# The inner 32x32 blocks of a triangular inversion by forward substitution on VectorE instead of four doubling levels on TensorE, with the work around it rearranged

## What was changed

The four inner levels go. ScalarE copies the 64 diagonal blocks of 32x32 side by side, each twice (`a_twice`); products with the identity on TensorE put one block into each partition (two partitions share a block, one for its even and one for its odd columns); VectorE solves all of them by forward substitution in 31 steps of a product and a subtraction; TensorE brings the columns back. Levels 4 and 5 stay, as 0 and 1. Around it: the value convolutions on VectorE stand before the substitution, the value tokens are made by TensorE and ScalarE before it, GpSimd zeroes and masks `ws` and no longer waits for two value convolutions, the gMLP's norm and product, the queries, the memory's norm, branch c, branch a and its layer norm move to other places, gate o is streamed before the projection of branch a, and places are lent at other units.

```diff
@@ -42,7 +42,7 @@
 
 RING = 8
 SLABS = [("kv", 8), ("conv", 8), ("pool_vg", 8), ("q", 4), ("u_dgate", 8), ("gate_p", 8), ("gate_c", 8),
-         ("gate_a", 8), ("proj_p", 4), ("proj_c", 4), ("proj_a", 4), ("gate_o", 8), ("proj_o", 4),
+         ("gate_a", 8), ("proj_p", 4), ("proj_c", 4), ("gate_o", 8), ("proj_a", 4), ("proj_o", 4),
          ("out", 8), ("xq", 8), ("xk", 8), ("xv", 8), ("xo", 8), ("w1", 32), ("w2", 32)]
 FIRST = {}
...
@@ -61,15 +61,15 @@
 
 
 LENT = [(RING + end("kv"), end("gate_o") - 1),
-        (RING + 4 + end("gate_a", 6), end("xk", 4) - 1),
-        (RING + 1 + end("gate_a", 2), None),
-        (RING + 2 + end("gate_a", 4), None),
-        (RING + 3 + end("gate_a", 6), None),
+        (RING + 1 + end("pool_vg"), end("xk", 4) - 1),
+        (RING + 2 + end("gate_c"), None),
+        (RING + 3 + end("gate_c"), None),
+        (RING + 4 + end("proj_c"), None),
         (RING + 5 + end("proj_c"), None),
-        (RING + 6 + end("proj_a"), None),
-        (RING + 7 + end("proj_a"), None),
-        (RING + 8 + end("gate_o"), None), (RING + 9 + end("gate_o"), None),
-        (RING + 10 + end("gate_o"), None)]
+        (RING + 6 + end("gate_o", 4), None),
+        (RING + 7 + end("gate_o", 4), None),
+        (RING + 8 + end("proj_a"), None), (RING + 9 + end("proj_a"), None),
+        (RING + 10 + end("proj_a"), None)]
 PLACES = RING + len(LENT)
...
@@ -180,8 +185,8 @@
         vn = vnew[:, :, :].rearrange("p h t -> p (h t)")
         late_ring = sb("late_ring", [P, 3, 2 * D])
 
-        places = ([ring[:, n, :] for n in range(RING)] + [mem_buf[:, 1, :], buf[:, 0, :], rows[:, 8:8 + 2 * D]]
-                  + [buf[:, n, :] for n in (6, 4, 2, 5, 3)] + [late_ring[:, n, :] for n in range(3)])
+        places = ([ring[:, n, :] for n in range(RING)] + [mem_buf[:, 1, :], buf[:, 0, :], buf[:, 6, :], buf[:, 4, :], rows[:, 8:8 + 2 * D]]
+                  + [buf[:, n, :] for n in (2, 5, 3)] + [late_ring[:, n, :] for n in range(3)])
...
@@ -252,6 +246,8 @@
         v_z = feats(5)
 
         x_c, y_c = (buf[:, 4, n * HALF:(n + 1) * HALF].rearrange("p (h c t) -> p h c t", h=HEADS, c=NC) for n in range(2))
+        solved = buf[:, 4, HALF:D].rearrange("p (r k) -> p r k", k=16)
+        prod = buf[:, 4, D:D + HALF]
...
@@ -305,8 +301,8 @@
                     sp.dma_start(ring[:, 0, 0:D], wall[0][:, 0:D]).then_inc(part_in, 16)
                     sp.dma_start(ring[:, 0, D:2 * D], wall[0][:, D:2 * D]).then_inc(raw_in[0], 16)
 
-            lent_free = [(unit_done, end("kv")), (s["v_t"], HEADS), (s["mem_ready"], 2),
-                         (s["lv_t"], 24), (s["lv_p"], 24), (s["s_mm"], 2 * (NC - 1)),
+            lent_free = [(unit_done, end("kv")), (s["v_t"], HEADS), (s["lv_t"], 2 * HEADS), (s["lv_p"], 2 * HEADS),
+                         (s["mem_ready"], 2), (s["s_mm"], 2 * (NC - 1)),
                          (s["u_mm"], 2 * NC), (s["u_mm"], 2 * NC)] + [(s["branch_tr"], NTH["o_t"])] * 3
...
@@ -530,10 +526,41 @@
                     t.transpose(own_part(ps[:, bank, :], j), src[:, j * P:(j + 1) * P], ident)
                 return t.transpose(hist_part(ps[:, bank, :]), src[:, 2 * P:3 * P], ident)
 
+            def block_diagonals(part):
+
+                for col in range(16 * part, 16 * part + 16):
+                    for q in range(4):
+                        at = slice(32 * q, 32 * q + 32)
+                        ins = t.matmul(ps[at, 4 + part, col % 16 * 32:(col % 16 + 1) * 32], a_twice[at, col, :], ident[at, at],
+                                       start=True, stop=True)
+                ins.then_inc(s["diag_t"], 1)
+
+            def solved_back():
+
+                pe.wait_ge(s["solved"], 1)
+                pe.wait_ge(s["v_tok"], HEADS)
+                for k in range(16):
+                    for q in range(4):
+                        at = slice(32 * q, 32 * q + 32)
+                        ins = t.matmul(ps[at, 6, k * 32:(k + 1) * 32], solved[at, :, k], ident[at, at], start=True, stop=True)
+                ins.then_inc(s["diag_t"], 1)
+
+            def value_tokens():
+
+                pe.wait_ge(s["v_silu"], HEADS)
+                pe.wait_ge(s["a_diag"], HEADS + 2)
+                for h in range(HEADS):
+                    transposes(4 + h, v_feat[:, h, :], NC).then_inc(s["v_t"], 1)
+
             pe.wait_ge(s["kv_taken"], 8)
-            pool_vg(range(0, 4))
+            pool_vg(range(0, 2))
             with_history(0, a_tok).then_inc(s["branch_tr"], 1)
-            pool_vg(range(4, KT))
+            pe.wait_ge(s["a_diag"], HEADS)
+            block_diagonals(0)
+            pool_vg(range(2, 5))
+            block_diagonals(1)
+            pool_vg(range(5, KT))
+            value_tokens()
 
             def q_own():
...
                     ins = t.matmul(ps[0:64, 3, g * P:(g + 1) * P], ws[:, g * OWN:(g + 1) * OWN], vn[:, g * P:(g + 1) * P],
                                    start=True, stop=True)
@@ -606,82 +634,63 @@
 
             def a_normed():
                 pe.wait_ge(s["a_norm"], 1)
-                transposes(2, a_tok, 4, width=OWN, part=slice(0, 64)).then_inc(s["branch_tr"], 1)
+                transposes(7, a_tok, 4, width=OWN, at=2 * P, part=slice(0, 64)).then_inc(s["branch_tr"], 1)
 
             gate_p = lambda kts: gate(0, "gate_p", kts)
...
+            def level_products(lv, n):
+
                 for h in range(HEADS):
-                    if lv == 0:
-                        pe.wait_ge(s["x0"], 1)
-                    elif lv == 5:
-                        pe.wait_ge(s["x_q64"], 4 + h + 1)
-                    else:
-                        pe.wait_ge(s["lv_y"], lv * 4 - 4 + h + 1)
+                    pe.wait_ge(*((s["x_q64"], 4 + h + 1) if lv else (s["x0"], 1)))
                     for c in range(NC):
-                        for first, second in level_tiles(lv):
-                            right = y_m[second, h, c, second] if lv == 5 else y_c[second, h, c, :]
-                            ins = t.matmul(ps[first, 4 + h, c * w:(c + 1) * w], a_m[second, h, c, first],
-                                           right_half(right, n) if n < 32 else right, start=True, stop=True)
+                        for first, second in halves_of(n):
+                            right = y_m[second, h, c, second] if lv else y_c[second, h, c, :]
+                            ins = t.matmul(ps[first, 4 + h, c * n:(c + 1) * n], a_m[second, h, c, first], right, start=True, stop=True)
                     ins.then_inc(s["lv_t"], 1)
-                fill(lv, 1)
+
+            def level_corrections(lv, n):
+
                 for h in range(HEADS):
                     pe.wait_ge(s["lv_masked"], lv * 4 + h + 1)
-                    if 0 < lv < 5:
-                        pe.wait_ge(s["lv_x"], lv * 4 - 4 + h + 1)
                     for c in range(NC):
-                        for first, _ in level_tiles(lv):
-                            left_side = x_q64[first, h, c, :] if lv == 5 else x_c[first, h, c, :]
-                            ins = t.matmul(ps[first, 4 + h, 256 + c * w:256 + (c + 1) * w], left_side, level_t[first, h, c, 0:w],
+                        for first, _ in halves_of(n):
+                            left_side = x_q64[first, h, c, :] if lv else x_c[first, h, c, :]
+                            ins = t.matmul(ps[first, 4 + h, 256 + c * n:256 + (c + 1) * n], left_side, level_t[first, h, c, 0:n],
                                            start=True, stop=True)
                     ins.then_inc(s["lv_p"], 1)
+
+            def quarters_back():
+
+                pe.wait_ge(s["x_q64"], 4)
+                for h in range(HEADS):
+                    pe.wait_ge(s["lv_y"], h + 1)
+                    for c in range(NC):
+                        ins = t.transpose(ps[0:64, 4 + h, c * 64:(c + 1) * 64], y_m[0:64, h, c, 0:64], ident[0:64, 0:64])
+                    ins.then_inc(s["x_q64_t"], 1)
+
+            q_own()
+            q_history()
+            pool_sums()
+            u_dgate(range(0, KT))
+            gate_p([0, 1, 2])
+            pool_weights()
+            solved_back()
+            gate_p([3, 4])
+            level_products(0, 32)
+            gate_p([5, 6, 7])
+            q_features()
+            level_corrections(0, 32)
+            gate_c([0, 1, 2])
+            quarters_back()
+            mix()
+            gate_c([3])
+            level_products(1, 64)
+            gate_c([4, 5])
+            level_corrections(1, 64)
+            gate_c([6, 7])
+            q_norms()
 
...
+            new_values(0)
+            gate_a([0, 1, 2])
+            state_update(0)
+            gate_a([3, 4])
+            state_keys(1)
+            gate_a([5, 6])
+            new_values(1)
+            gate_a([7])
+            attn_products()
+            c_features()
+            state_update(1)
+            proj_p([0, 1])
+            state_keys(2)
+            proj_p([2, 3])
+            new_values(2)
+            proj_c([0, 1])
+            state_update(2)
+            proj_c([2, 3])
```

(147 more changed lines are left out.)

189 lines of the change are left out of this document (40 added, 149 removed).

## The program it belongs to

```python
a = jnp.where(strict, jnp.einsum('bnhid,bnhjd->bnhij', kb, k) * decay, 0.0)
rhs = jnp.concatenate([v * beta[..., None], kb * jnp.exp(gam)[..., None]], axis=-1)
sol = lax.linalg.triangular_solve(a + jnp.eye(C, dtype=f32), rhs, left_side=True,
                                  lower=True, unit_diagonal=True)
u, w = sol[..., :Dv], sol[..., Dv:]
...
def step(state, xs):
    u_n, w_n, attn_n, qd_n, kd_n, gl_n = xs
    v_new = u_n - jnp.einsum('bhck,bhkv->bhcv', w_n, state)
    o_n = (jnp.einsum('bhck,bhkv->bhcv', qd_n, state)
           + jnp.einsum('bhij,bhjv->bhiv', attn_n, v_new))
    state = (state * jnp.exp(gl_n)[..., None, None]
             + jnp.einsum('bhck,bhcv->bhkv', kd_n, v_new))
    return state, o_n
...
vg = layernorm(vg, gm_ln_g, gm_ln_b)
mixed = jnp.einsum('gts,bnsgc->bntgc', ws, vc) + gm_bs.T[:, :, None]
c = u * mixed.reshape(B, S, GM_W)
```

## Baseline

| | |
|---|---|
| time, median of 2 runs | 369.32 us (366.94 to 371.7) |
| the profiled execution, its own time | 371.12 us |
| span of its slowest core (core 1) | 369.1 us; the eight cores 353.1 to 369.1 us |
| mean granted clock of core 1 | 0.897 |
| TensorE busy | 330.2 us (89%), 2879 matmul records |
| VectorE, ScalarE, GpSimd busy | 140.9, 105.5, 47.6 us |
| DMA | 105.20 MB, mean 285 GB/s |
| chain that ended last | PE 80%, DMA 12%, issue 4%, DVE 2%, ACT 2% |

### Profiler output for the unedited kernel

The page is one execution under the profiler, slowest core; times in us unless marked ns, Lnnn a source line. Parts: engine busy times, 40 slices in busy tenths (PEclk is TensorE's granted clock), DMA queues, the critical chain, the costliest instruction groups (busy, mean ns, idle before and its releaser), DMA issues.

```text
span 369.1 us, 6612 instructions; the slowest of 8 cores (353.1 to 369.1 us)
## 1 busy us (share of the span) xinstructions
PE 330.2 (89%) x2879; PEld 177.5 (48%) x2879; DVE 140.9 (38%) x330; ACT 105.5 (29%) x202; POOL 47.6 (13%) x67
## 2 busy tenths in 40 slices
PE   0799999999987979699999999998999999999664
PEld 0488888465563445255656454223756333333111
DVE  0777986365145855582536341100322011000002
ACT  1773191560413216172202034112322021110001
POOL 0000000010006999860000000000000000000000
PEclk9999999999987758678888888888889999999998
DMA  7999991699979948679999899999999999999991
GB/s 165 327 323 278 265 322 63 165 320 336 324 279 296 257 146 254 190 244 277 337 327 297 256 295 325 330 344 336 336 336 333 336 336 321 347 334 323 350 320 52
DMA packets 16013, 105.20 MB, mean 285 GB/s; under 512 B 1904, under 2 KB 2416, under 8 KB 3952
## 3 DMA queue, kind: packets, MB, share of 16 engines
q1 hardware_dynamic: 14832, 101.57, 86.4%
q10 hardware_dynamic: 1152, 3.22, 2.9%
HBM read 104.51 MB, written 0.26 MB: 284 GB/s over the span
## 4 chain that ended last, share of the span: by engine, by line
PE 80%; DMA 12%; issue 4%; DVE 2%; ACT 2%; SPq 0%; DVEq 0%; ACTq 0%
PE ps L362 33%; DMA late_ring<-wall 9%; PE ps L398 4%; PE ps L401 4%; PE ps L406 4%; PE ps L476 4%; PE ps L355 4%; DMA ring<-wall 3%; PE ps L671 3%; PE ps L682 3%; PE ps L484 3%; PE ps L801 2%; PE ps L827 2%; PE ps L521 2%; PE ps L834 2%
## 5 line engine op out<-in xcount | busy, mean ns | idle before, releaser
L362 PE MATMUL ps<-ring,h_last 128*64 128x512 f32 x136 | 44.4, 759 | 0.0
L398 PE MATMUL ps<-x_hi,w_hi 128*128 128x512 f32 x64 | 26.4, 413 | 11.6 <-ACT w_hi L928 11.6
L362 PE MATMUL ps<-ring,lhs 128*64 128x512 f32 x104 | 26.2, 645 | 0.4 <-DVE lhs L1542 0.4
L401 PE MATMUL ps<-x_lo,w_hi 128*128 128x512 f32 x64 | 26.0, 406 | 0.0
L918 POOL TENSOR_TENSOR tap_tmp<-a_feat,cols 128x256 f32<-128x256 f32 x31 | 20.4, 659 | 36.1 <-DVE buf L1230 33.8
L920 POOL TENSOR_TENSOR a_conv<-tap_tmp,a_conv 128x256 f32<-128x256 f32 x30 | 24.6, 819 | 2.4
L1535 DVE TENSOR_TENSOR resid<-resid,ps 128x256 f32<-128x256 f32 x6 | 2.2, 416 | 52.1 <-PE ps L362 52.1
L1230 DVE SCALAR_TENSOR_TENSOR buf<-buf,cols 128x509 f32<-128x509 f32 (+2 forms) x24 | 19.7, 819 | 0.9
L362 PEld LDWEIGHTS ps<-ring,h_last 128*64 128x64 f32 x136 | 11.2, 163 | 18.0 <-issue 17.6
L398 PEld LDWEIGHTS ps<-x_hi,w_hi 128*128 128x128 f32 x64 | 12.5, 195 | 14.9 <-ACT w_hi L928 12.3
L406 PE MATMUL ps<-x_hi,w_lo 128*128 128x512 f32 x64 | 16.0, 394 | 0.0
(11 more groups left out here) (294 smaller groups left out, 515.2 us busy)
## 6 DMA issues: line engine op xcount, KB each, us to landing
ring<-wall SPq DMA_DIRECT2D x58, 1024.0 KB, 14.0
buf<-wall SPq DMA_DIRECT2D x18, 1024.0 KB, 20.4
late_ring<-wall SPq DMA_DIRECT2D x9, 1024.0 KB, 23.0
rows<-wall SPq DMA_DIRECT2D x4, 1024.0 KB, 19.3
mem_buf<-wall SPq DMA_DIRECT2D x3, 1024.0 KB, 8.0
buf<-x_t SPq DMA_DIRECT2D x4, 512.0 KB, 11.7
ring<-wall SPq DMA_DIRECT2D x4, 512.0 KB, 20.1
rows<-rows_d ACTq DMA_DIRECT2D x1, 1088.0 KB, 14.2
```

The lines of the kernel that those rows point to most:

```text
L362: ins = t.matmul(ps[e * 64:e * 64 + 64, bank, :], left, w[:, e * HALF:(e + 1) * HALF], start=first, stop=last)
L398: t.matmul(ps[:, n % HEADS, :], w, x_hi[:, k, :], start=k == 0, stop=False)
L401: t.matmul(ps[:, n % HEADS, :], w, x_lo[:, k, :], start=False, stop=False)
```

## Measured

The kernel now needs 2.6% less time.

| | before | after |
|---|---|---|
| time, median | 371.04 us (10 runs) | 357.82 us (11 runs) |
| lowest run | 364.32 us | 356.22 us |
| ratio after to before | | 0.9743, 95% interval 0.9689 to 0.9797 |
| span of the slowest core in the profile | 369.1 us (core 1) | 357.2 us (core 2) |
| all eight cores in the profile | 353.1 to 369.1 us | 348.4 to 357.2 us |

The kernel became faster: by 13.2 us between the medians, by 2.6% by the ratio. In some executions of either kernel the cores of a die are granted a lower clock and take some per cent longer; the ratios and their intervals leave such executions out.

A forecast was written before the change was run, and what follows sets the result against it. TensorE was taken to bound the inversion stage, the weights' stream what follows. A net 12 to 17 us off at the recurrence's end and about 16 us of idle stream gave 369.3 - 13 = 356 us, range 346 to 366 us.

The forecast's parts named there:

- 12 to 17 us less on TensorE's path: Inversion stage: net saving forecast at the end of the recurrence, from inner levels removed, batches and waits added, a wait gone.
- Eight batches at about 23 us by the chain: Inner levels of the inversion: removing eight steps of 64 products takes about 23 us out of TensorE's chain.
- Three new batches at 4 to 8 us: Around the substitution: 64 products each, diagonal blocks out twice, solved ones back; 1.3 us each, 4 us at an issue gap.
- 3 us for closer waits around ScalarE's copies: Around the value tokens and in the late branch a: closer waits for ScalarE's copies may cost 3 us.
- 3 us back from TensorE's wait for VectorE near 196 us: Near 196 us: TensorE's 3 us wait for VectorE's branch and layer-norm work goes away.
- The substitution at 14 to 17 us, hidden behind 25 us of TensorE's work: VectorE: 62 dependent small operations, 14 to 17 us, hidden by TensorE's queries, gates and value transposes, about 25 us.
- Afterwards the stream sets the pace and gives back its idle share, about 16 us, of which 13 us come through: Weights' stream, 90 to 230 us: idle shares of 2.0, 5.5, 6.8 and 1.5 us; end some 13 us earlier.
- The strongest way to the other side: Substitution slowed by GpSimd's convolution beyond 35 us, TensorE standing 25 us, end near 378 us; slower by over 2%: 0.06.
- The rival, that the earlier places and new orders are the gain: Products-put-back run: new places, orders and earlier value work gain it, products free; 356 to 360 us, DMA share unchanged.

## Looking back

### Why the prediction was right

**The main cause.** The kernel became faster because TensorE no longer runs the eight batches of 64 small products of the four inner levels, with the idle stretches among them for which the profile shows no releaser ("issue"). In the kernel before they kept it from taking slabs of weights, so that places came free late: the queue that requests the weights waited 132 to 151 us for TensorE's slab products on the eight cores, 101 to 126 us in the kernel after, and 98 to 105 us with the levels left out. The weights' stream, which sets the end, ran at 231 GB/s between 110 and 165 us in the kernel before and at 324 GB/s in the kernel after. With these levels alone left out of the kernel before, on TensorE and VectorE, the time fell from 363.8 to 343.4 us, 20.4 us. The change as a whole took 13.2 us between the medians (371.04 to 357.82 us) and some 10 us by the ratio (0.9743, 0.9689 to 0.9797), so what it puts in the levels' place gives back 7 to 11 us of the 20.4, as far as different chips can be set against each other.

**The clock's part.** The levels cost more than their own time. Between 110 and 165 us the granted clock was 0.73 to 0.92 on the eight cores of the kernel before and 1.00 on all eight with the levels left out. A slab record of 128x512 took 788 ns at 0.73, 652 ns at 0.92 and 600 ns at 1.00. By busy time over records (29.9 us for 90, 29.4 us for 110, 20.8 us for 88) slower slabs held TensorE, as an estimate, some 9 us in that stretch on the slowest core and 3 us on the core with the highest clock. This was no term of the forecast. How much of the 20.4 us comes by the clock and how much by the batches and their gaps was not separated.

**The forecast.** It was 356 us, in 346 to 366 us, from 12 to 17 us less on TensorE's path and 13 us at the end. The result and the main mechanism came as forecast: fewer small products on TensorE, then the stream at its pace. That 13.2 us were measured where 13 were forecast is partly luck, since terms were missing on both sides: the clock's part on one, a hole in the stream on the other. The terms for TensorE's path do not add up to their sum either: 23 us off, 4 to 8 us and 3 us on, and another 3 us off is 15 to 19 us, not 12 to 17. The steps fared differently.

- *Eight batches at about 23 us by the chain.* Supported. The chain of the slowest core has 12.0 us of these products and 11.6 us of "issue" among them, and leaving the levels out gave 20.4 us at the end. The end is another quantity than TensorE's path, and the clock has a part in it. On the eight cores of the kernel before, TensorE sat idle 7 to 10 us in front of these products with no releaser but "issue".
- *Three new batches at 4 to 8 us.* Right: the diagonal blocks out 3.2 us and the solved ones back 2.0 us of work, 5.2 us, and no gap of "issue" above 0.2 us fell on them.
- *3 us for closer waits around ScalarE's copies.* Mis-sized, in what it left out. ScalarE's sixteen copies took 0.64 us each, 10.2 us, and TensorE stood 5.1 us for them. More than that, from 85 to 115 us TensorE has few slabs to take: it waits, runs the two batches, and makes the value tokens. The stream moved 181 GB/s between 90 and 110 us instead of 302, 2.4 MB or 7 us of it. This hole was not in the sum. It is of the size of the difference between 20 and 13 us; that it is the reason was not shown, as no run closed it. It isn't the copies alone: without them, reading the matrices directly, the kernel took 358.7 us beside 359.4 us. The batches then ran into issue gaps of 2.6 to 3.8 us, and the stream still moved only 186 GB/s.
- *3 us back from TensorE's wait for VectorE near 196 us.* Not borne out. The 3 us were VectorE's stretch of the chain; TensorE had other work during it and was busy 19.2 of the 20 us between 185 and 205 us. In the kernel after it was busy 18.6 us there, with a wait of 1.4 us for ScalarE. So there was next to nothing to get back.
- *The substitution at 14 to 17 us, hidden behind 25 us of TensorE's work.* The size missed, the consequence held. The forecast's sum had no term for GpSimd, which stood only among its risks. The substitution took 28.6 us: its operations took 0.19 to 0.30 us before GpSimd's convolution began and mostly 0.66 to 0.78 us beside it. With the convolution held back until the blocks were solved the same 62 operations took 15.9 us, and the kernel was no faster (360.7 us; the kernel before on that chip 363.8 us, the kernel after on others 357.8 and 359.4 us). So it was hidden, but with nothing to spare: TensorE stood 0 to 2.6 us for it, by core. Of the Trainium skill, the page "SBUF — State Buffer", section "SBUF: two separate sides", says that a VectorE operation with two inputs in SBUF and GpSimd's reads exclude each other for a whole instruction; both operations of a step are of that kind, and the two traces agree, 28.6 against 15.9 us.
- *Afterwards the stream sets the pace and gives back its idle share, about 16 us, of which 13 us come through.* The mechanism was right. In the kernel after the DMA share between 110 and 165 us was 0.99 to 1.00 on all eight cores. With half of the products of w1 left out, 13.7 us less busy time of TensorE, the time stayed (359.0 beside 359.4 us). The size came out by partly other numbers. The share between 110 and 165 us rose from 0.78 to 0.99, 12 us, but between 90 and 110 us it fell from 0.90 to 0.55, 7 us. Some of the rest is a higher rate at the same share of 1.00: 335 against 308 GB/s between 165 and 185 us. Between 185 and 205 us the stream moved less, 270 against 311 GB/s, at a share of 0.83; then more, 327 against 290 up to 230 us. Over 90 to 230 us the stream moved 298 against 274 GB/s, 3.4 MB, or 10 us at 336 to 341 GB/s, of the 11.9 us between the two spans. Why the rate at a share of 1.00 differs was not tested.
- *The strongest way to the other side: a substitution over 35 us, with TensorE standing 25 us.* Its contention was real, its size was not: 28.6 us and at most 2.6 us.

**What the rearrangement did.** The rival, that the earlier places and new orders are the gain, fell: leaving the levels out without any of it gave more than the whole change. The kernel after with three of its places lent as late as before took 359.1 us, with the stream at 313 GB/s between 110 and 165 us. The eight batches, put back into the kernel after, took it to 391.9 us (385.7 us at the lowest), more than they cost in the kernel before. What the new orders are worth beside the substitution was not measured.

### What to carry to other kernels

Price a batch of tiny products by its stretch in the chain, gaps of "issue" included, and ask what it keeps TensorE from: here the loss was slabs not taken and places not freed, at a stream that sets the end. Look at the granted clock of the stretch too, as the slabs beside the batches took longer for it. Before counting a wait in the chain as TensorE's, look whether TensorE was idle in it. When such work moves to another engine, look for the hole that the handover makes in the stream (copies, spreading out, bringing back), as well as for the length of the new work; and set long chains of small two-input VectorE operations apart from GpSimd's work, or count those beside it at more than double (0.66 to 0.78 us each, not 0.19 to 0.30 us).

### What the runs showed of the hardware

- **Gaps of "issue" stood in dense batches of small products.** With the products put back, TensorE waited 5.18 us in one gap within a batch and 11.5 us in all on the slowest core. The instruction queue moved 14 packets (0.23 MB) in the kernel without the levels, 17 (0.28 MB) in the one after, 22 (0.36 MB) before and 25 (0.41 MB) with the products put back; the second and the last rows are

```profile
q8 instruction: 17, 0.28, 0.3%
```

```profile
q8 instruction: 25, 0.41, 0.4%
```

  That the gaps are waits for these packets is inferred, not shown. When the copies were out, a batch that had run without a gap after a 5.1 us wait began earlier and met one of 3.7 us. The Trainium skill, "Runtime: NRT & Kernel Launch", section "Instruction fetch mechanics", says that instructions come in blocks of 16 KiB by a DMA queue and that this is mostly hidden. The packets agree in size (0.41 MB by 25 is 16 KB); if the gaps are this fetch, it was not hidden here.
- **The granted clock was lower where the small batches ran.** Between 110 and 165 us it was 0.73 in the slowest core of the kernel before, 0.89 in that of the kernel after and 1.00 with the levels left out; with the products put back it was 0.64 between 130 and 185 us (1.00 is 2.4 GHz, half of it the lower level). It does not follow TensorE's idle time core by core: in the kernel before two cores stood 9.1 and 8.3 of these 55 us, one at 0.73 and the other at 0.92.
- **Cores at a lower mean clock took longer, also where the stream sets the end.** On one chip the median core at 0.96 and above took 362.5 us in the kernel before and 352.1 us in the kernel after, and the median core near 0.90 took 366.4 and 353.9 us, so 4 and 2 us more. With ScalarE's copies left out it was 351.7 and 357.3 us, 6 us more.
- **A copy of 32 partitions by 256 elements took ScalarE 0.64 us**, as long as copies of 128 partitions by 512 (0.60 us from PSUM). It reads four rows of 32 twice over and writes with a step; which of the two costs was not tried.
